# Opening of a two-layer transformer kernel: four of sixteen modulation pieces on TensorE, squares added in pairs on VectorE, identity products from the constants' arrival on

**Profile.** How to read it: one execution, slowest core, us unless ns; L and a number is a source line. 1 busy time by engine, 2 the same in 40 slices (tenths; PEclk the granted TensorE clock), 3 DMA queues, 4 the chain that set the end, 5 groups by cost and what they waited for, 6 DMA issues and landing times.

```text
span 2249.3 us, 32224 instructions
## 1 busy us (share of the span) xinstructions
PE 2183.9 (97%) x11911; PEld 1953.7 (87%) x11911; DVE 1561.1 (69%) x3031; ACT 921.0 (41%) x1513; POOL 1242.5 (55%) x670
## 2 busy tenths in 40 slices
PE   6999999999999999999999999999999999999999
PEld 6897989888888877888999999999998888888887
DVE  5726777575455656442899999999984667776665
ACT  3235576332455424431334333555553333333332
POOL 1624222375213341232588788766657777787875
PEclk9999999999999999999999999999999999999999
DMA  7253424222221441233478788999989999999995
GB/s 281 87 178 113 141 91 136 83 93 95 88 83 66 137 145 38 75 105 130 135 259 286 264 293 270 341 356 333 356 294 342 360 356 335 367 356 363 352 359 218
DMA packets 164475, 492.41 MB, mean 219 GB/s; under 512 B 15072, under 2 KB 64608, under 8 KB 162912
## 3 DMA queue, kind: packets, MB, share of 16 engines
q1 hardware_dynamic: 107872, 305.79, 39.6%
q0 software_dynamic: 36864, 134.23, 16.0%
q10 hardware_dynamic: 19584, 50.34, 5.9%
HBM read 437.87 MB, written 52.43 MB: 218 GB/s over the span
## 4 chain that ended last, share of the span: by engine, by line
PE 40%; DVE 8%; POOL 2%; DMA 1%; issue 1%; ACT 0%; DVEq 0%; ACTq 0%; POOLq 0%
PE ps L2472 22%; PE ps L2436 14%; PE ps L2454 4%; POOL t_split L2581 1%; DVE arena L2700 1%; DVE arena L2669 1%; DVE arena L2660 1%; DVE arena L2661 1%; DVE norm_rows L2638 1%; DVE rope L2638 1%; DVE arena L2665 1%; DVE arena L2695 1%; DVE arena L2638 1%; DVE arena L2656 1%; DVE arena L2703 0%
## 5 line engine op out<-in xcount | busy, mean ns | idle before, releaser
L2581 POOL TENSOR_TENSOR t_split<-t_raw,t_split 128x1024 fp32r<-128x1024 f32 x225 | 550.3, 2447 | 211.3 <-ACT t_split L2507 208.3
L262 POOL TENSOR_TENSOR w_split<-ring,w_split 128x1024 fp32r<-128x1024 f32 x113 | 271.4, 2403 | 509.8 <-ACT w_split L254 464.0
L2436 PE MATMUL ps<-h_hi,t_split 128*128 128x384 f32 x2048 | 537.2, 338 | 5.2 <-ACT e_gel L2513 3.0
L2472 PE MATMUL ps<-t_split,w_split 128*128 128x512 f32 x2304 | 523.1, 389 | 3.3 <-DVE t_split L2755 1.8
L2472 PEld LDWEIGHTS ps<-t_split,w_split 128*128 128x128 f32 x2304 | 432.2, 188 | 94.0 <-DVE t_split L2755 2.2
L286 PE MATMUL ps<-h_hi,w_split 128*128 128x512 f32 x1328 | 417.6, 392 | 0.0
L2507 ACT ACTIVATE t_split<-t_raw 128x1024 fp32r<-128x1024 f32 x256 | 270.3, 1057 | 339.6 <-PE ps L2472 241.3
L2436 PEld LDWEIGHTS ps<-h_hi,t_split 128*128 128x128 f32 x2048 | 373.7, 189 | 7.4 <-POOL t_split L2581 3.9
L2436 PE MATMUL ps<-h_lo,t_split 128*128 128x384 f32 x1024 | 344.0, 336 | 0.0
L286 PEld LDWEIGHTS ps<-h_hi,w_split 128*128 128x128 f32 x1328 | 249.3, 188 | 52.6 <-issue 0.7
L286 PE MATMUL ps<-h_lo,w_split 128*128 128x512 f32 x664 | 258.4, 389 | 0.0
(11 more groups left out here) (354 smaller groups left out, 3273.2 us busy)
## 6 DMA issues: line engine op xcount, KB each, us to landing
ring<-w_stream SPq DMA_DIRECT2D x203, 512.0 KB, 3.4
t_raw<-u_table SPq DMA_DIRECT2D x128, 512.0 KB
t_raw<-v_table SPq DMA_DIRECT2D x128, 512.0 KB
gelu_scratch<-e_gel ACTq DMA_DIRECT2D x128, 192.0 KB
gates_scratch<-arena ACTq DMA_DIRECT2D x8, 3072.0 KB
arena<-gelu_scratch SPq DMA_DIRECT2D x32, 768.0 KB, 6.4
arena<-gates_scratch SPq DMA_DIRECT2D x32, 768.0 KB
first<-w_stream SPq DMA_DIRECT2D x16, 512.0 KB, 15.5
```

What stands on the lines that cost most here:

```text
L262: pool.tensor_tensor(w_split[:, i % RS, 1, :], ring[:, n % R, :], w_split[:, i % RS, 0, :].bitcast(F32), ALU.subtract).then_inc(lo_done, 1)
L2436: mm = pe.matmul(ps[:, 6 + n % 2, 0:NT], t_split[:, n % RAWS, u, k * P:(k + 1) * P], h_parts[h][:, k, P:T], start=(k + u + h == 0), stop=( ...
L2472: mm = pe.matmul(ps[:, 2 * i + half, :], w_split[:, b % 2, w, at:at + P], t_split[:, m % RAWS, v, half * 512:(half + 1) * 512], start=(n + ...
L2581: pool.tensor_tensor(t_split[:, m % RAWS, 1, :], t_raw[:, m % RAWS, :], t_split[:, m % RAWS, 0, :].bitcast(F32), ALU.subtract).then_inc(t_ ...
```

**Timings so far.**

| | us |
|---|---|
| median of 3 runs | 2250.26 (2246.61 to 2257.29) |
| the profiled execution | 2251.47 |
| its span, first to last instruction | 2249.3 |
| PE busy in the span | 2183.9 (97%) |
| DVE busy | 1561.1 (69%) |
| first phase, in the timeline | 0 to about 40 |

**Computes.**

```python
def rms_norm(x, g):
    y = xf * lax.rsqrt(jnp.mean(xf * xf, axis=-1, keepdims=True) + NORM_EPS)
    return y * g

def adaln_norm(x, c, g, w_ada, b_ada):
    mod = jax.nn.silu(c) @ w_ada + b_ada
    shift, scale, gate = jnp.split(mod, 3, axis=-1)
    h = rms_norm(x, g) * (1.0 + scale[:, None, :]) + shift[:, None, :]
    return h, gate[:, None, :]
```

**Modification.** Four pieces (8, 10, 12 and 15) go to PE in place of one. They are laid side by side in bank 6 of PSUM with the folded chunk, and DVE adds the five columns of each output with one reduction. DVE adds the eight squares in four pairs (`dve_pair`), between its first modulation pieces, so that PE sums four pairs in place of eight squares. PE runs products of the identity with the first 256 columns of the constants (`keep_warm`): twelve from the arrival of the constants on, and five single ones further on. Their results are not used. Chunk 0 is folded ahead of the pieces on PE. The DMAs of the sixteen pieces are grouped on semaphores in another way, four of them on the ring's own semaphores, so the ring's first four DMAs now each wait for the earlier use of their semaphore to land.

```diff
-FIRST_GROUPS = (1, 1, 2, 3, 3, 3, 2, 1)
-BY_PE = 8
+FIRST_GROUPS = (1, 1, 2, 2, 2, 1, 2, 1)
+FIRST_SEM = (0, 1, "r0", "r1", 2, 2, 3, 3, 4, 4, 6, 6, "r2", "r3", 5, 7)
+BY_PE = (8, 10, 12, 15)
...
+                if m < FIRST_PIECES:
+                    sp.wait_ge(piece_in[n % R], 16)
...
+        def keep_warm(pe, n):
+            for _ in range(n):
+                pe.matmul(ps[:, 3, 0:CONST_FIRST], ident, cst[:, 0:CONST_FIRST], start=True, stop=True)
...
             def pe_sums_stored(self, pe):
-                self.squared.wait(pe, KD)
+                self.paired.wait(pe, KD // 2)
                 for i in range(TT):
-                    for k in range(KD):
-                        at = i if k < KD - 1 else 2 * TT + i
+                    for k in range(0, KD, 2):
+                        at = i if k < KD - 2 else 2 * TT + i
                         mm = pe.matmul(ps[:, 7, at:at + 1], self.sq[:, k, tile_tokens(i)], C("ones")[:, 0:1],
-                                       start=(k == 0 or k == KD - 1), stop=(k >= KD - 2))
+                                       start=(k == 0 or k == KD - 2), stop=(k >= KD - 4))
                 mm.then_inc(self.summed.sem, 1)
+
+            def dve_pair(self, dve, k):
+                self.squared.wait(dve, k + 2)
+                dve.tensor_tensor(self.sq[:, k, :], self.sq[:, k, :], self.sq[:, k + 1, :],
+                                  ALU.add).then_inc(self.paired.sem, 1)
...
                 pe.wait_ge(const_in, 16)
+                keep_warm(pe, 12)
                 n0.pe_sums_stored(pe)
-                pe.wait_ge(first_in[first_of[BY_PE]], 16 * FIRST_GROUPS[first_of[BY_PE]])
+                keep_warm(pe, 1)
+                ada_chunk(pe, 0, ada_sum0, 4)
                 pe.wait_ge(silu_done, 1)
-                for b in range(KD):
-                    pe.matmul(ps[:, 4, 32 + b:33 + b], first_at[BY_PE][:, b * P:(b + 1) * P],
-                              csil[:, 0, BY_PE - KD:BY_PE - KD + 1], start=True, stop=True)
-                ada_chunk(pe, 0, ada_sum0, 4)
-                n0.pe_spread(pe)
+                for j in BY_PE:
+                    first_landed(pe, j)
+                    for b in range(KD):
+                        at = (2 + BY_PE.index(j)) * KD + b
+                        pe.matmul(ps[:, 6, at:at + 1], first_at[j][:, b * P:(b + 1) * P],
+                                  csil[:, 0, j - KD:j - KD + 1], start=True, stop=True)
+                    keep_warm(pe, 1)
+                    if j == 10:
+                        n0.pe_spread(pe)
                 ada_chunk(pe, 1, ada_sum0, 6)
...
-                pieces(range(11))
-                n0.dve_chain(dve, lambda: pieces(range(11, 13)))
-                pieces(range(13, FIRST_PIECES))
+                for j in range(KD):
+                    pieces((j,))
+                    if j < KD // 2:
+                        n0.dve_pair(dve, 2 * j)
+                n0.dve_chain(dve, lambda: pieces(range(KD, 10)))
+                pieces(range(10, FIRST_PIECES))
```

More of the change, by code:

```diff
@@ L221, in build, with first_landed @@
         first_in = [sem(f"first_in{i}") for i in range(len(FIRST_GROUPS))]
-        first_of = [i for i, n in enumerate(FIRST_GROUPS) for _ in range(n)]
+        first_sem = [piece_in[int(i[1])] if i in ("r0", "r1", "r2", "r3") else first_in[i] for i in FIRST_SEM]
+        def first_landed(eng, j):
+            eng.wait_ge(first_sem[j], 16 * FIRST_SEM.count(FIRST_SEM[j]))
         first_at = [place(f"first{j}", at, [PIECE])[:, :] for j, at in enumerate(
@@ L250, in split_hi @@
             Work.hi += 1
-            act.wait_ge(piece_in[n % R], 16 * (n // R + 1 - FIRST_PIECES // R))
+            act.wait_ge(piece_in[n % R], 16 * (n // R + 2 - FIRST_PIECES // R))
             if i >= RS:
@@ L273, in piece_ready @@
                 return w_split[:, split_of[n] % RS, :, :]
-            pe.wait_ge(piece_in[n % R], 16 * (n // R + 1 - FIRST_PIECES // R))
+            pe.wait_ge(piece_in[n % R], 16 * (n // R + 2 - FIRST_PIECES // R))
             return ring[:, n % R, :]
@@ L340, in ada_piece @@
             c = csil[:, which, k:k + 1]
-            if j == BY_PE:
+            if j in BY_PE:
                 dve.wait_ge(ada_used, j)
@@ L345, in ada_piece @@
             if j < FIRST_PIECES:
-                dve.wait_ge(first_in[first_of[j]], 16 * FIRST_GROUPS[first_of[j]])
+                first_landed(dve, j)
                 block = first_at[j]
             else:
-                dve.wait_ge(piece_in[piece % R], 16 * (piece // R + 1 - FIRST_PIECES // R))
+                dve.wait_ge(piece_in[piece % R], 16 * (piece // R + 2 - FIRST_PIECES // R))
                 block = ring[:, piece % R, :]
@@ L353, in ada_piece @@
                 dve.wait_ge(ada_taken, chunk - 1)
-            if k == 0 or j == BY_PE + 1:
+            if k == 0 or j == BY_PE[0] + 1:
                 dve.tensor_scalar(total, block, c, None, ALU.mult).then_inc(ada_used, 1)
@@ L505, in __init__ @@
                     self.sq = area(at, KD, T)
+                    self.paired = since("col_totaled", KD // 2)
                 else:
@@ L659, in _ @@
                 for j in range(FIRST_PIECES):
-                    sp.dma_start(first_at[j], w_stream[ada_list[j]]).then_inc(first_in[first_of[j]], 16)
+                    sp.dma_start(first_at[j], w_stream[ada_list[j]]).then_inc(first_sem[j], 16)
                 ask_pieces(sp, FIRST_PIECES + R)
@@ L700, in pieces @@
                         ada_piece(dve, j, ada_sum0)
-                pieces(range(11))
-                n0.dve_chain(dve, lambda: pieces(range(11, 13)))
-                pieces(range(13, FIRST_PIECES))
+                for j in range(KD):
[4 more added lines that the diff above has]
+                pieces(range(10, FIRST_PIECES))
                 dve.wait_ge(ada_taken, 1)
                 dve.tensor_tensor(mod[:, 0:8], ps[:, 4, 0:8], S("adab")[:, 0:8], ALU.add).then_inc(mod0_done, 1)
-                dve.tensor_tensor(mod[:, 8:16], ps[:, 4, 32:40], S("adab")[:, 8:16], ALU.add).then_inc(mod0_done, 1)
+                dve.wait_ge(ada_taken, 2)
+                dve.tensor_reduce(mod[:, 8:16], ps[:, 6, KD:(2 + len(BY_PE)) * KD].rearrange("p (g b) -> p b g", b=KD),
+                                  AX.X, ALU.add).then_inc(mod0_done, 1)
                 dve.wait_ge(mod0_done, 2)
-                dve.wait_ge(ada_taken, 2)
-                dve.tensor_tensor(mod[:, 8:16], ps[:, 6, 8:16], mod[:, 8:16], ALU.add).then_inc(mod0_done, 1)
+                dve.tensor_tensor(mod[:, 8:16], mod[:, 8:16], S("adab")[:, 8:16], ALU.add).then_inc(mod0_done, 1)
                 dve.wait_ge(mod0_done, 3)
@@ L2741, in weigh @@
                     dve.wait_ge(gel_in[s], 16 * (b // 2 + 3))
-                    dve.wait_ge(gate_in[s], 16 * (b // 2 + 4))
+                    dve.wait_ge(gate_in[s], 16 * (b // 2 + 3))
                     gel = gelb[:, s, :].rearrange("p (e c t) -> p e c t", e=VB, t=CHUNK)
```

**Forecast.** PE, at the lower clock level, was taken to bound the opening; 9.9 on PE plus 0.2 on DVE's tail gave +10.1 us (bounds 9.8 to 11.4) on 2251.47, so 2261.6, with an 8-in-10 range of 2254 to 2265.5.

**After the run.** New time over old: 1.0038, so close to no change.

| | before | changed |
|---|---|---|
| median of 20 runs, us | 2251.2 (2244.62 to 2260.63) | 2260.6 (2252.99 to 2266.72) |
| profiled execution, span, us | 2249.3 | 2264.6 |
| DVE's first scaling starts, us | 40.21 | 49.64 |

The ratio of the changed kernel to the one before is 1.0038, with a 95% interval of 1.0027 to 1.0050: 8.6 us slower, 6.1 to 11.3 (the two medians lie 9.4 apart). The forecast was 2261.6 and no change that clears 0.5%.

The account below looks back on a forecast made before the run.

Parts of the forecast that it names:

- PE sets the end, DVE's relief is hidden: First phase: PE ends it at 49.0; DVE's own pieces end near 30 and it waits 19 us for PE.
- The pairs end near 17.6 and set the start of the squares: Opening: DVE's last pair done near 17.6, PE's sums start at 17.7 whatever the clock; identity products end at 16 to 17.5.
- The twelve identity products raise the level: Ahead of the squares: PE's clock rises after some 3 to 6 us of these products, which start at about 9.4.
- The level falls in or just behind the squares and doesn't return: PE's clock falls between 19 and 22; from chunk 0 on all is priced at the lower level.
- +9.9 us on PE: From chunk 0 at 23.3: 20.5 one-column products, 3.4 identity products, 1.84 spread; PE ends at 49.0 against 39.11.
- +0.2 on DVE's tail: End of first phase: five-column reduction 0.19 us in place of a 0.17 addition, bias addition about 0.2; bounds 0.1 and 0.69.
- Passed on as it is: Second phase begins at the lower clock level in either case, so the opening's loss reaches the end unchanged.
- The rival built on it: First phase: the higher clock level holds to the end, PE ends at 36.0, total 2248.3 us; chance 0.06.
- the one in which the twelve don't raise the level: Opening: clock stays low, squares end at 26.5, PE at 53.0, +13.9 and 0.2, total 2265.6 us; chance 0.05.
- The partial case: Pieces on PE: higher level holds for part or returns once, 1.7 us off per group of eight; 2250 to 2260; chance 0.07.

Follow-up runs that it names:

- the four pieces alone: The changed kernel without the pairs and without any identity products; DVE's first scaling at 50.39 us, one execution 2260.6 us.
- the pieces on the moving side: The changed kernel with its four pieces as 512-column moving operands, csil's column as weights, no single identity products; scaling at 43.30 us, one execution 2251.5 us.
- the one-piece kernel: The changed kernel with one piece on PE, two identity products behind each four squares products, four behind chunk 0, piece 8 and spread; scaling 45.83 us, ratio 1.0007.
- The run with pairs and the twelve: The changed kernel with one piece on PE and without the five single identity products; scaling at 38.53 us, 0.9982 of the kernel before.
- the three profiles with four identity products behind the squares: The changed kernel with four identity products per place: four pieces, scaling 55.74 us, ratio 1.0028; one piece, profiled twice, 45.49 and 38.62 us, ratio 0.9986.

**Why the prediction was right.**

- **PE sets the end, DVE's relief is hidden.** Right: DVE was done at 30.3 and waited 18.4 us (19 were said).
- **The pairs end near 17.6 and set the start of the squares.** Right: 17.5 and 17.63. But PE had no idle time ahead of the squares: the twelve identity products ended at the same moment, not between 16 and 17.5.
- **The twelve identity products raise the level.** Right; it rose at 15.4, 5.9 us after they began.
- **The level falls in or just behind the squares and doesn't return.** Right: it fell at 22.2, just behind them, and chunk 0 at 22.92 and all behind it ran at 0.50. PE was waiting for DVE at that moment, but the wait is not the cause: with four identity products in its place the level fell at 22.1 all the same. That it is the long stretch of one-column products is well supported. Without identity products it never rose in the opening (the four pieces alone, 3.41 us a group to the end); with wide ones among the squares it held in one profile, 1.84 us a group; with the pieces on the moving side it came back. Against it stands the one-piece kernel, where the same alternation in the squares did not hold it. So the fall is explained; what would prevent it each time is open.
- **+9.9 us on PE.** Measured +9.6 (45.27 + 3.41 = 48.68 against 39.11). The 0.3 to 0.4 us are the start of chunk 0, 22.92 where 23.3 was said, and it was DVE that set it: its piece 7 ended at 22.87 and not at 23.1. From chunk 0 on the sum holds: 25.76 us against 25.7. A single identity product extends over 0.99 us, but the group behind it starts its records closer, 3.28 us in place of 3.41, so it adds 0.86, as priced.
- **+0.2 on DVE's tail.** It was -0.1: the reduction took 0.20 as bounded, but the last step of `amp` took 0.17 where it had taken 0.46. In the kernel before, POOL's two subtractions ran until 39.86, beside that step; in the changed one they were done long before. The run with pairs and the twelve shows the same meeting, larger. With both, the handover came 9.43 later, below the 9.8 that the prediction gave as its lower bound; that bound had no room for a tail that gets shorter. (With the tail at 0.69 its upper bound would be 11.7, not 11.4.)
- **Passed on as it is.** In the two profiles DVE is still 9.6 us apart at 100 us. To the end of the kernel it is shown within the scatter only: the time moved by 8.6 (6.1 to 11.3) for 9.43 in the opening. The closeness of the total, 2261.6 against 2260.6, is in part luck. It was added to one execution of a kernel whose executions lie 16 us apart, and that one, 2251.47, happened to lie beside the median of the 20. The profiled execution of the changed kernel took 2266.72.

The Trainium skill, "TensorE: Matmul & The Clock Gate", section "Why this matters for your kernels", says that sustained TensorE work brings the full clock and that idle gaps lose it. This case's traces don't agree: PE was busy without a gap from 22.92 to 48.68 and stayed at 0.50. The rival built on it, that the level holds to the end, is out in both profiles of the changed kernel, and so is the one in which the twelve don't raise the level. The partial case, in which the level comes back once, did not happen in these two profiles, but it is what the three profiles with four identity products behind the squares show, and the one-piece kernel with its squares held.

**What to carry to other kernels.**

Price TensorE's work by the clock level of the stretch it runs in, read from the time between records: 0.21 us a record against 0.11 here. During one-column f32 products the weight loads are busy nearly all the time (13.73 of 13.78 us in the squares of the kernel before). Moving more of them to TensorE cost 3.4 us for each eight, and in no opening here did they bring the clock up by themselves, up to 36 us of them and the spread without a gap (the four pieces alone); the same product with the large operand moving did, in its one profile. Put filler products only where TensorE waits anyway: the twelve ahead of the squares ended 0.1 us behind DVE's pairs and gave 1.7 us, the five further on cost 3.6 and gave nothing. And before work is taken off an engine, look whether that engine ends the phase.

**What the runs showed of the hardware that was not expected.**

- An alternation of one-column and 256-column products held the higher level for 30 us in one execution (14.7 to 45.4). In another kernel's, with the same alternation in the squares, the level fell at 20.1 and did not come back for 17 us (to 37.2). One and the same kernel got it back at 26.0 in one execution and at 41.0 in another. So such an alternation can't be relied on from one profile; what decides it is not shown.
- A DVE addition of 128 x 8 with both operands in SBUF took 1.26 and 0.87 us beside POOL's subtractions of 128 x 1024, and 0.17 without them. Both times, and in the kernel before, the DVE step ended 0.02 us behind POOL's. A phase's last small DVE steps should not meet a long POOL operation.
- The runs' scatter goes with this clock. Among the 17 runs of the kernel before that were timed beside the first experiments, the eight of 2243.99 to 2249.47 us have mean granted clocks of 0.984 to 0.989, the nine of 2254.27 to 2262.82 have 0.977 to 0.982. A change of less than 10 us can't be told from single executions; twenty runs of each kernel gave it to 2.6 us either way, and the timeline of the stage gives it to some 0.3.
